# Output projection in three f16 products, alternating row halves and one-column norms in a two-block mixer kernel

## The chip, the cores and the metric

The kernel runs on one core of a Trainium2 chip. The metric is the device time of one execution in microseconds (us); the time of a kernel is the median of several runs. TensorE (PE) multiplies, ScalarE (ACT) applies functions, VectorE (DVE) and GpSimd (POOL) work elementwise, SyncE (SP) issues the transfers of the weights.

## The reference

Two blocks work on x (256 tokens, 1024 wide). What bears on this change is the first half of block 1:

```
p   = rms_norm(x) @ w_in                      # 2.8k columns
ssd = gated state-space mixer, 8 heads        # ends in a norm over 2 groups of 256 columns:
      y * rsqrt(mean(y*y) + eps) * g
rwk = RWKV7 mixer, 8 heads of 64 columns      # begins with a norm of every head's key:
      kk = kk / max(sqrt(sum(kk*kk)), 1e-12)
      # then a recurrence over the 256 tokens, here in 2 chunks of 128:
      # per chunk and head a triangular 128x128 system is solved
mix = concat(ssd, rwk)                        # 256 x 1024
h   = x + rms_norm(mix @ w_out)               # "out1", w_out is 1024 x 1024
```

Behind it come a gated FFN with a short convolution, and block 2: an HGRN2 and an attention mixer, a cross attention over a second input `mem`, a squared-ReLU MLP and a last norm.

## The kernel before

**Layout.** Activations lie transposed: 1024 features are 8 tiles of 128 partitions, and the 256 tokens are the columns. Weights come in chunks through a ring of four slots (4096 f32 per partition each) that SP fills ahead. A matmul takes 128x128 of the weights as its stationary operand and 256 columns of the activation.

**f32 or three f16 products.** Some weights are multiplied as they come, in f32 (w_in, L702; w_out, in `narrow`, L601). Others are "split": ACT writes 64 times the weight as f16 (`split_high`, L475), DVE writes what that leaves over as a second f16 (`split_low`, L484), and PE makes high x high, low x high and high x low (`product3`, L496). 64 is taken out again by the norm behind.

**Order.** Each engine runs a list written out by hand (the last 200 lines), and a step that needs another engine's result waits on that engine's semaphore: `mark` names a step, `at` is its count. So an engine that waits holds everything that stands behind in its list.

**RWKV norm.** DVE makes kk, ACT its squares (L1263), PE sums them over each head with a matmul that leaves each sum on all 64 partitions of the head (`pe_head_norm`, L1243, between tiles of the input projection at i == 19), ACT takes roots (L1268), and DVE runs a maximum, a reciprocal and five products over 128x1024 (`dve_rwkv_scaled`, L1319 to L1332), which make the operands AT, BT and KT. Behind it in DVE's list stands `dve_dt` (L844), the step size of the SSD mixer, which also needs ACT's exponential (L827); PE's turns of v (L1349) and their copies by ACT stand ahead of that exponential.

**SSD norm.** The same pattern over two groups, with roots on 128x256 (L1038) and two reciprocals (L1008). Then the solve begins; its first instruction on DVE is L1516.

**The solve** (`pe_rwkv_chunk`, `dve_rwkv_chunk`, `act_rwkv_chunk`, for chunks c = 0 and 1). Heads come as two groups g of four, group g on partitions 64g to 64g+63. `product` (L1384) multiplies with 64 rows: first all four heads of one group, then the other. The inverse of the triangle is grown in levels m = 2, 4, 8, 16, 32 (numbered n = 0 to 4). A level is: PE makes P (L1413), DVE masks it (L1538), PE makes dX (L1423, L1427), DVE adds it (L1546). A last step, P64 (PE L1437, DVE L1554, PE L1448), joins the halves of 64. Between the levels PE runs pieces of another job, the keys of the cross attention ("mem parts", `pe_mem_part`, L1155, 12 f16 matmuls each): parts 1 to 5 of a chunk stand at the end of levels 0 to 4. Their weights are split a quarter at a time, by ACT (`mem_high`, L1127) and DVE (`mem_low`, L1134), into two buffers in turn, so that

```
def mem_high(act, n):
    ...
        act.wait_ge(*at("mem quarter used", n - 2))
```

holds ACT until PE has made the second part of quarter n-2. Quarters 2, 3 and 4 thus wait for parts 1, 3 and 5, at the ends of levels 0, 2 and 4 of chunk 0; quarters 6 and 7 for those of levels 0 and 2 of chunk 1.

**End of the mixer.** `pe_rwkv_end`, `dve_rwkv_end` (L1663 to L1686) and `act_rwkv_end` make the output norm of RWKV in two halves, which DVE writes into `mix`; `narrow` runs out1 over the eight tiles of mix, the SSD's four first; ACT squares the result (L644), DVE sums (L529, L532), PE totals it (`norm_total`, L549). Meanwhile ACT and DVE split the first weights of the next steps (L475, L484), ACT ahead of and DVE behind its part of the norm.

Of the kernel before, what the change touches and what calls it, by code (L numbers as in the profile page):

```python
# [17 lines left out]
ALU = mybir.AluOpType  # L18
# [5 lines left out]
P = 128  # L24
# [272 lines left out]
def build(nc, w, out, known):  # L297

    with ExitStack() as ctx:
# [271 lines left out]

        def wide(pe, chunk, j, bank, half):
# [13 lines left out]
        def narrow(pe, name, ktiles, src, src_ready, label, free, order=None):  # L586
# [8 lines left out]
            def product(i, kk, m):  # L595
# [3 lines left out]
                last = i == order[-1] and kk == min(4, ktiles - 4 * i) - 1  # L599
                if not split:  # L600
                    return nc.tensor.matmul(out_, slot(name, "rows", i)[:, kk, cols], src[:, k, :], start=first,  # L601
                                            stop=last, skip_group_check=True)
# [5 lines left out]
            for i in order:  # L608
# [5 lines left out]
                for kk in range(n):  # L614
                    pe.wait_ge(*at(*src_ready(4 * i + kk)))
                    if split:
                        pe.wait_ge(*at("low", SPLIT_NO[(name, "rows", i)], kk))
# [67 lines left out]
        def pe_project1(pe):  # L685
            for i, (kind, j) in enumerate(TILE_OF):
# [174 lines left out]

        def pe_ssd(pe):
# [72 lines left out]
        def dve_ssd(dve):  # L935
# [70 lines left out]
            for g in range(2):  # L1006
                dve.wait_ge(*at("ssd group root", g))
                nc.vector.reciprocal(GT[:, 2 * g:2 * g + 2, :].rearrange("p a b -> p (a b)"),  # L1008
                                     zs[:, 2 * g, :]).then_inc(*mark("ssd_vector"))
                dve.wait_ge(*so_far("ssd_vector"))  # L1010
                for j in range(2):
                    i = 2 * g + j
                    nc.vector.scalar_tensor_tensor(mix[:, i, :], YS[:, i, :], par("ssd_norm", i),
                                                   GT[:, 2 * g:2 * g + 2, :].rearrange("p a b -> p (a b)"),
                                                   ALU.mult, ALU.mult).then_inc(*mark("ssd_vector", "mix1", i))

        def act_ssd(act):
# [11 lines left out]
            for g in range(2):  # L1029
                act.wait_ge(*at("ssd exponent", 1, g, 3))  # L1030
                nc.scalar.activation(EX[g], EX[g], ACT.Exp).then_inc(*mark("ssd_act", "ssd decays", 1, g))
            for g in range(2):
# [3 lines left out]
            for g in range(2):  # L1036
                act.wait_ge(*at("ssd group total", g))
                nc.scalar.activation(zs[:, 2 * g, :], banks[g][:, 0:T], ACT.Sqrt, bias=eps[:, 0:1],  # L1038
                                     scale=1.0 / 256).then_inc(*mark("ssd_act", "ssd group root", g))
# [8 lines left out]
        def pe_ssd_norm(pe):  # L1048
            for g in range(2):
                pe.wait_ge(*at("ssd squares", g))  # L1050
                pe.wait_ge(*at("ssd exponent", 0, 1, 3))
                for j in range(2):
                    mm = nc.tensor.matmul(banks[g][:, 0:T], ones, xbc[:, 2 * g + j, :], start=(j == 0), stop=(j == 1))
                mm.then_inc(*mark("ssd_pe", "ssd group total", g))
# [183 lines left out]
        def pe_head_norm(pe):  # L1238

            pe.wait_ge(*at("decay sigmoid", 3))  # L1240
            pe.wait_ge(*at("k squares"))
            for i in range(2):
                mm = nc.tensor.matmul(banks[6 + i][:, :], head_ones, flat(KSQ)[:, 512 * i:512 * i + 512],  # L1243
                                      start=True, stop=True)
                mm.then_inc(*mark("lora_pe", "k sums", i))
# [19 lines left out]
        def act_rwkv_exponentials(act):  # L1265
            for i in range(2):
                act.wait_ge(*at("k sums", i))
                nc.scalar.activation(flat(KSQ)[:, 512 * i:512 * i + 512], banks[6 + i][:, :], ACT.Sqrt).then_inc(  # L1268
                    *mark("rwkv_act", "k norms", i))
            act.wait_ge(*at("cumulative"))  # L1270
            nc.scalar.activation(flat(E1), flat(CS), ACT.Exp, scale=-DECAY_SCALE).then_inc(*mark("rwkv_act", "E1"))
            nc.scalar.activation(flat(E2), flat(CS), ACT.Exp, scale=DECAY_SCALE).then_inc(*mark("rwkv_act", "E2"))
            act.wait_ge(*at("cumulative before"))
            nc.scalar.activation(flat(E0), flat(E0), ACT.Exp, scale=-DECAY_SCALE).then_inc(*mark("rwkv_act", "E0"))
            act.wait_ge(*at("state exponent"))
# [39 lines left out]

        def dve_rwkv_scaled(dve):

            dve.wait_ge(*at("k norms", 1))
            nc.vector.tensor_scalar(flat(KSQ), flat(KSQ), 1e-12, None, ALU.max).then_inc(*mark("rwkv_vector"))  # L1319
            dve.wait_ge(*so_far("rwkv_vector"))  # L1320
            nc.vector.reciprocal(flat(KSQ), flat(KSQ)).then_inc(*mark("rwkv_vector"))
            dve.wait_ge(*so_far("rwkv_vector"))
            nc.vector.tensor_tensor(flat(KK), flat(KK), flat(KSQ), ALU.mult).then_inc(*mark("rwkv_vector", "kk unit"))
            dve.wait_ge(*so_far("rwkv_vector"))
            nc.vector.tensor_tensor(flat(BT), flat(KK), flat(A_), ALU.mult).then_inc(*mark("rwkv_vector"))
            dve.wait_ge(*so_far("rwkv_vector"))
            dve.wait_ge(*at("E2"))
            nc.vector.tensor_tensor(flat(BT), flat(BT), flat(E2), ALU.mult).then_inc(*mark("rwkv_vector", "BT"))
            dve.wait_ge(*at("E0"))
            nc.vector.tensor_tensor(flat(E0), flat(E0), flat(KK), ALU.mult).then_inc(*mark("rwkv_vector", "AT"))  # L1330
            dve.wait_ge(*so_far("rwkv_vector"))
# [4 lines left out]
        def pool_rwkv_prepare(pool):  # L1336
# [3 lines left out]
                *mark("rwkv_pool", "cumulative before"))  # L1340
            pool.wait_ge(*at("E1"))
# [10 lines left out]
        def pe_rwkv_turn(pe):  # L1352

            pe.wait_ge(*at("k norms", 1))
# [26 lines left out]
        def product(pe, g, c, bank, left, right):  # L1381
            for j in range(4):
                lo = 64 * g
# [1226 lines left out]
```

## Time and profile before

| | |
|---|---|
| median of 3 runs | 915.97 us (914.0 to 922.33) |
| the profiled execution | 916.34 us |
| its span in the profile | 914.5 us |
| mean granted clock of TensorE, share of full | 0.946 |
| PE busy | 868.2 us, 95% of the span |
| DVE busy | 586.8 us, 64% |
| ACT busy | 392.7 us, 43% |
| POOL busy | 69.3 us, 8% |

Busy counts instructions only, not waits; a share is the mean over the whole program. Times of rows are from the start of the span. Square brackets at a row's end hold the idle time of the engine ahead of it, and the engine that ended it.

### The profile page before, as it was taken

Reading aid. Unit: us, or ns where it says so; the run is one execution under the profiler, and the core shown is the slowest. Engines: PE = TensorE matmul, PEld = TensorE weight load, DVE = VectorE, ACT = ScalarE, POOL = GpSimd, SP = SyncE. Lnnn points to the kernel's source line nnn. Section 1 sums busy time; section 2 is a strip of 40 time slices with the busy share of each in tenths; the row PEclk is TensorE's granted clock in tenths of the full one; section 3 lists DMA queues with packets and bytes.
Section 4 is the critical chain, followed back from the end, with each engine's and each line's share of the span. In section 5 each row is a group of like instructions: output and inputs, shape, how many; then the busy total and the mean of one; then the engine's idle time right before and its main releaser. Section 6 shows DMA issues by size and latency. Waiting matters only on the chain.

```text
span 914.5 us, 15365 instructions
## 1 busy us (share of the span) xinstructions
PE 868.2 (95%) x6606; PEld 742.8 (81%) x6606; DVE 586.8 (64%) x858; ACT 392.7 (43%) x615; POOL 69.3 (8%) x89
## 2 busy tenths in 40 slices
PE   5999778998999999999999999999999999999997
PEld 4798666997995868888888687858887888888886
DVE  2779967344332868999985677655747558665442
ACT  4445441010002355666675476313445456564333
POOL 1131012100100010111110010000020020000000
PEclk9999976997998999999999999976999999999998
DMA  9770400020020272555558536500163705555201
GB/s 339 296 302 27 168 28 1 1 93 1 1 94 0 92 275 95 190 204 206 208 197 306 211 103 266 185 1 1 71 248 142 270 8 186 206 221 219 93 1 47
DMA packets 66484, 128.05 MB, mean 140 GB/s; under 512 B 3696, under 2 KB 27504, under 8 KB 66288
## 3 DMA queue, kind: packets, MB, share of 16 engines
q1 hardware_dynamic: 65104, 122.92, 37.2%
q0 software_dynamic: 592, 2.92, 0.8%
q8 instruction: 52, 0.85, 0.4%
q10 hardware_dynamic: 720, 1.23, 0.4%
q14 instruction: 16, 0.13, 0.0%
HBM read 126.01 MB, written 1.05 MB: 139 GB/s over the span
## 4 chain that ended last, share of the span: by engine, by line
PE 70%; DVE 20%; ACT 6%; issue 2%; DMA 1%; POOL 0%; DVEq 0%; SPq 0%; ACTq 0%
PE bank L496 18%; PE bank L604 17%; DVE arena L484 6%; PE bank L601 6%; DVE arena L1768 3%; PE bank L1856 3%; PE bank L1155 2%; PE bank L1423 2%; PE bank L1427 2%; PE bank L1413 2%; PE bank L702 2%; ACT arena L475 1%; PE bank L1384 1%; ACT hg L511 1%; DVE arena L808 1%
## 5 line engine op out<-in xcount | busy, mean ns | idle before, releaser
L484 DVE SCALAR_TENSOR_TENSOR arena<-ring,arena 128x1024 f16<-128x1024 f32 x194 | 229.3, 1229 | 75.7 <-ACT arena L475 75.4
L496 PE MATMUL bank<-hg,arena 128*128 128x256 f16 x2496 | 275.0, 273 | 0.9 <-DVE arena L484 0.9
L496 PEld LDWEIGHTS bank<-hg,arena 128*128 128x128 f16 x2496 | 243.2, 98 | 32.4 <-issue 2.4
L475 ACT ACTIVATE arena<-ring 128x1024 f16<-128x1024 f32 x194 | 191.9, 1045 | 85.8 <-PE bank L604 51.8
L604 PE MATMUL bank<-arena 128*128 128x256 f16 x1296 | 142.2, 273 | 0.2 <-DVE arena L484 0.2
L604 PEld LDWEIGHTS bank<-arena 128*128 128x128 f16 x1296 | 126.6, 98 | 15.5 <-issue 0.9
L601 PE MATMUL bank<-mix,ring 128*128 128x256 f32 x256 | 55.7, 379 | 1.1 <-ACT arena L1700 1.1
L601 PEld LDWEIGHTS bank<-mix,ring 128*128 128x128 f32 x256 | 48.5, 190 | 8.4 <-issue 1.9
L702 PE MATMUL bank<-hg,ring 128*128 128x256 f32 x224 | 50.8, 387 | 3.8 <-DMA ring<-in_w_in_dram 3.8
L702 PEld LDWEIGHTS bank<-hg,ring 128*128 128x128 f32 x224 | 43.4, 195 | 10.8 <-DMA ring<-in_w_in_dram 4.2
L511 ACT ACTIVATE hg<-h,params 128x256 f16<-128x256 f32 (+1 forms) x48 | 23.9, 498 | 56.4 <-DVE h L2184 42.8
L1768 DVE SCALAR_TENSOR_TENSOR arena<-arena,params 128x256 f32<-128x256 f32 x88 | 36.6, 478 | 0.7 <-ACT arena L1802 0.7
L1546 DVE TENSOR_TENSOR arena<-bank,arena 128x512 f32<-128x512 f32 x20 | 13.8, 692 | 31.1 <-PE bank L1427 31.1
L496 PE MATMUL bank<-xv,arena 128*128 128x256 f16 x288 | 32.1, 273 | 0.0
L496 PEld LDWEIGHTS bank<-xv,arena 128*128 128x128 f16 x288 | 28.0, 98 | 4.0 <-issue 0.8
L1413 PE MATMUL bank<-arena 128*128 128x64 f32 x160 | 22.9, 301 | 7.2 <-DVE arena L1526 7.2
L1413 PEld LDWEIGHTS bank<-arena 128*128 128x128 f32 x160 | 22.0, 219 | 8.4 <-DVE arena L1526 8.2
L1127 ACT ACTIVATE sqs<-ring 128x1024 f16<-128x1024 f32 x4 | 4.2, 1054 | 54.5 <-PE bank L1155 54.5
L2184 DVE SCALAR_TENSOR_TENSOR h<-bank,h 128x512 f32<-128x512 f32 x12 | 8.2, 686 | 30.2 <-PE bank L604 20.7
L1423 PE MATMUL bank<-arena 128*128 128x64 f32 x160 | 24.6, 303 | 0.0
L1427 PE MATMUL bank<-arena 128*128 128x64 f32 x160 | 24.5, 303 | 0.0
L1856 PE MATMUL bank<-arena,hg 128*128 128x512 f16 x96 | 23.9, 415 | 0.1
(348 smaller groups left out, 1080.1 us busy)
## 6 DMA issues: line engine op xcount, KB each, us to landing
ring<-in_w_in_dram SPq DMA_DIRECT2D x13, 2048.0 KB, 9.0
ring<-in_ffn_w_up_dram SPq DMA_DIRECT2D x22, 1024.0 KB, 7.4
ring<-in_w_ff_dram SPq DMA_DIRECT2D x8, 2048.0 KB, 8.9
ring<-in_w_ff_dram SPq DMA_DIRECT2D x16, 1024.0 KB, 6.5
ring<-in_ffn_w_down_dram SPq DMA_DIRECT2D x11, 1024.0 KB, 6.0
ring<-in_w_out_dram SPq DMA_DIRECT2D x8, 1024.0 KB, 6.2
ring<-in_w_xk_dram SPq DMA_DIRECT2D x2, 2048.0 KB, 11.9
ring<-in_w_xv_dram SPq DMA_DIRECT2D x2, 2048.0 KB, 7.7
```

The lines of the kernel that those rows point to most:

```text
L475: nc.scalar.activation(quarter(halves_of(chunk)[0], chunk, q), quarter(slot(*chunk), chunk, q), ACT.Copy, scale=W_SCALE).then_inc(*mark("w ...
L484: nc.vector.scalar_tensor_tensor(quarter(halves_of(chunk)[1], chunk, q), quarter(slot(*chunk), chunk, q), W_SCALE, quarter(halves_of(chunk ...
L496: mm = nc.tensor.matmul(out_, weight[a][:, k, cols], src[:, k, b, :], start=(first and i == 0), stop=(last and i == 2), skip_group_check=True)
L511: nc.scalar.activation(hg16[:, m, 0, :] if split else hg[:, m, :], src[:, m, :], ACT.Copy, scale=par(gain, m)).then_inc(*mark("norm_gained ...
L601: return nc.tensor.matmul(out_, slot(name, "rows", i)[:, kk, cols], src[:, k, :], start=first, stop=last, skip_group_check=True)
L604: mm = nc.tensor.matmul(out_, halves_of((name, "rows", i))[a][:, kk, cols], src[:, k, b, :], start=(first and n == 0), stop=(last and n == ...
L702: mm = nc.tensor.matmul(halves(b % 4)[:, i % 2, :], slot("w_in", kind)[:, k, j * P:(j + 1) * P], hg[:, k, :], start=(k == 0), stop=(k == K ...
L1413: mm = nc.tensor.matmul(banks[3 * g][:, 64 * j:64 * j + 64], st["LT"][:, j, :], x, start=True, stop=True)
L1423: mm = nc.tensor.matmul(banks[3 * g + 1][:, 64 * j:64 * j + 64], st["XT"][:, j, :], x, start=True, stop=True)
L1427: mm = nc.tensor.matmul(banks[3 * g + 1][:, 256 + 64 * j:320 + 64 * j], p[:, j, :], x, start=True, stop=True)
L1768: nc.vector.scalar_tensor_tensor(uacc[r][:, i, :], uraw[r][:, i, tap:tap + T], par("ffn_conv_w", 2 * FFT * tap + tile0 + i), uacc[r][:, i, :],
L1856: mm = nc.tensor.matmul(banks[b0 + c][:, :], hg16[:, k, b, c * C:(c + 1) * C], w_[a][:, k, :], start=(k == 0 and n == 0), stop=(k == KT - ...
```

## The change

1. **RWKV norm.** The sums of a head become one column each: `pe_head_sums` (8 matmuls with 2 columns, at tile i == 17) gives 128x16. ACT's root and DVE's maximum and reciprocal (`dve_head_rates`, behind k prime) work on 128x16. At i == 19 PE spreads them back with 16 matmuls against the identity; DVE multiplies from PSUM. The product of A and E2 goes from DVE to POOL.
2. **SSD norm.** The same: 8 one-column matmuls, root and reciprocal on 128x4, 4 matmuls that spread (`pe_ssd_rates`), DVE's scalings read PSUM. PE's solve waits for the last of them.
3. **Row halves.** `products` replaces `product`: head j of group 0, head j of group 1, next j.
4. **out1.** w_out is split into f16 during the solve, in eight rows of 128x1024: `out1_high` stands behind each `mem_high` in ACT's list, `out1_low` stands in DVE's. Rows 0 and 4 go to `hg`, the others into space of the ring that the row ahead left free. mix gets f16 halves too (`act_mix1_high`, `dve_mix1_low`, and in `dve_rwkv_end`), and `narrow` makes three f16 products for w_out.
5. The norm behind out1 takes another epsilon, as its sums now carry 64 squared. No transfer is added.

```diff
+        def out1_high(act, q):
+            if q % 4 == 0:
+                act.wait_ge(*at("chunk", CHUNK_NO[("w_out", "rows", q // 4)]))
+                act.wait_ge(*at("proj1", PBANKS - 1))
+            else:
+                act.wait_ge(*at("out1 weights low", q - 1))
+            nc.scalar.activation(out1_halves(q)[:, 0, :], out1_words(q), ACT.Copy, scale=W_SCALE).then_inc(
+                *mark("out1_weights_high", "out1 weights high", q))
+        def out1_low(dve, q):
+            dve.wait_ge(*at("out1 weights high", q))
+            nc.vector.scalar_tensor_tensor(out1_halves(q)[:, 1, :], out1_words(q), W_SCALE, out1_halves(q)[:, 0, :],
+                                           ALU.mult, ALU.subtract).then_inc(
+                *mark("out1_weights_low", "out1 weights low", q))
...
+                if name == "w_out":
+                    for n, (a, b) in enumerate(((0, 0), (1, 0), (0, 1))):
+                        mm = nc.tensor.matmul(out_, out1_halves(k)[:, a, cols], mix1_16[k][:, b, :],
+                                              start=(first and n == 0), stop=(last and n == 2), skip_group_check=True)
...
+                if i == 17:
+                    pe_head_sums(pe)
                 if i == 19:
                     pe_head_norm(pe)
...
-            for g in range(2):
-                dve.wait_ge(*at("ssd group root", g))
-                nc.vector.reciprocal(GT[:, 2 * g:2 * g + 2, :].rearrange("p a b -> p (a b)"),
-                                     zs[:, 2 * g, :]).then_inc(*mark("ssd_vector"))
...
+            nc.vector.reciprocal(group_rate, group_rate).then_inc(*mark("ssd_vector", "ssd group rates"))
...
+            for i in range(2):
+                dve.wait_ge(*at("k rates bank", i))
+                nc.vector.tensor_tensor(KK[:, 2 * i:2 * i + 2, :], halves(6 + i), KK[:, 2 * i:2 * i + 2, :],
+                                        ALU.mult).then_inc(*mark("rwkv_vector", *(("kk unit",) if i else ())))
...
+            pool.wait_ge(*at("k prime"))
+            nc.gpsimd.tensor_tensor(flat(BT), flat(A_), flat(E2), ALU.mult).then_inc(
+                *mark("rwkv_pool", "rate scaled"))
...
-        def product(pe, g, c, bank, left, right):
+        def products(c, i, left, right, label):
+
             for j in range(4):
-                lo = 64 * g
...
+                for g in range(2):
+                    lo = 64 * g
+                    mm = nc.tensor.matmul(quarters(3 * g + i)[:, j, :], left[lo:lo + 64, j, c * C:(c + 1) * C],
+                                          right[lo:lo + 64, j, c * C:(c + 1) * C], start=True, stop=True)
...
                 if n in (1, 3):
                     mem_low(dve, 4 * c + n // 2 + 2)
+                if n in (0, 2):
+                    out1_low(dve, 4 * c + n // 2)
...
+            out1_low(dve, 4 * c + 2)
             for g in range(2):
                 dve.wait_ge(*at("P64 bank", c, g))
...
+            out1_low(dve, 4 * c + 3)
+            if c:
+                dve_mix1_low(dve)
...
-            for n in range(4 * c + 2, 4 * c + 5):
-                mem_high(act, n)
+            for i in range(3):
+                mem_high(act, 4 * c + 2 + i)
+                out1_high(act, 4 * c + i)
+            out1_high(act, 4 * c + 3)
+            if c:
+                act_mix1_high(act)
...
-            norm_root(act, "post_mix", 0)
+            norm_root(act, "post_mix", 0, eps_column=3)
```

What the order of the instructions becomes, at three places. First ACT's list at the start of chunk 0's solve, before and after (L1127 and L1183 are `mem_high`, L587 is `out1_high`, L1188 and L1244 the last step ahead of the solve, L1593 and L1679 the copy of G behind the levels):

```order
L1188 ACTIVATE rcol<-bank 128x2
L1127 ACTIVATE mix<-ring 128x1024
L1127 ACTIVATE sqs<-ring 128x1024
L1127 ACTIVATE mix<-ring 128x1024
L1127 ACTIVATE sqs<-ring 128x1024
L1593 ACTIVATE arena<-bank 128x256 x2
```

```order
L1244 ACTIVATE rcol<-bank 128x2
L1183 ACTIVATE mix<-ring 128x1024
L1183 ACTIVATE sqs<-ring 128x1024
L587 ACTIVATE hg<-ring 128x1024
L1183 ACTIVATE mix<-ring 128x1024
L587 ACTIVATE ring<-ring 128x1024
L1183 ACTIVATE sqs<-ring 128x1024
L587 ACTIVATE ring<-ring 128x1024 x2
L1679 ACTIVATE arena<-bank 128x256 x2
```

Each row of w_out now stands behind a quarter of the keys' weights that waits for PE. Second, DVE's list in the first levels of chunk 0, before and after (L1134 and L1190 are `mem_low`, L1538 and L1614 mask P, L1546 and L1622 add dX, L592 is `out1_low`):

```order
L1134 SCALAR_TENSOR_TENSOR mix<-ring,mix 128x1024
L1538 TENSOR_TENSOR arena<-bank,consts 128x128x2 x2
L1546 TENSOR_TENSOR arena<-bank,arena 128x2x128x2 x2
L1538 TENSOR_TENSOR arena<-bank,consts 128x64x4 x2
L1546 TENSOR_TENSOR arena<-bank,arena 128x2x64x4 x2
L1134 SCALAR_TENSOR_TENSOR sqs<-ring,sqs 128x1024
```

```order
L1190 SCALAR_TENSOR_TENSOR mix<-ring,mix 128x1024
L1614 TENSOR_TENSOR arena<-bank,consts 128x128x2 x2
L1622 TENSOR_TENSOR arena<-bank,arena 128x2x128x2 x2
L592 SCALAR_TENSOR_TENSOR hg<-ring,hg 128x1024
L1614 TENSOR_TENSOR arena<-bank,consts 128x64x4 x2
L1622 TENSOR_TENSOR arena<-bank,arena 128x2x64x4 x2
L1190 SCALAR_TENSOR_TENSOR sqs<-ring,sqs 128x1024
```

`out1_low` of row 0 stands ahead of the mask of level 1, and row 1 in the same way ahead of that of level 3. Third, DVE's list in the RWKV norm, before and after (from the maximum on; L749 to L808 and L797 to L856 are the convolution of the SSD, L844 and L892 its step size):

```order
L808 SCALAR_TENSOR_TENSOR arena<-arena,params 128x256 x6
L1319 TENSOR_SCALAR mix<-mix 128x1024
L1321 RECIPROCAL mix<-mix 128x1024
L1323 TENSOR_TENSOR arena<-arena,mix 128x1024
L1325 TENSOR_TENSOR arena<-arena 128x1024
L1328 TENSOR_TENSOR arena<-arena 128x1024
L1330 TENSOR_TENSOR arena<-arena 128x1024
L1332 TENSOR_TENSOR arena<-arena 128x1024
L844 TENSOR_SCALAR arena<-arena 8x256
```

```order
L1389 TENSOR_SCALAR small<-small 128x16
L1391 RECIPROCAL small<-small 128x16
L797 SCALAR_TENSOR_TENSOR arena<-bank,rstd 128x2x256
L851 TENSOR_SCALAR arena<-arena,params 128x256 x2
L856 SCALAR_TENSOR_TENSOR arena<-arena,params 128x256 x6
L797 SCALAR_TENSOR_TENSOR arena<-bank,rstd 128x2x256
L851 TENSOR_SCALAR arena<-arena,params 128x256 x2
L856 SCALAR_TENSOR_TENSOR arena<-arena,params 128x256 x6
L1397 TENSOR_TENSOR arena<-bank,arena 128x512 x2
L1401 TENSOR_TENSOR arena<-arena 128x1024
L1403 TENSOR_TENSOR arena<-arena 128x1024
L1404 TENSOR_TENSOR arena<-arena 128x1024
```

The maximum and the reciprocal shrink and go ahead of the convolution, two instructions of half the size take the place of the first product, and one product has left the list.

## Rows read from the trace of the kernel before

**Rows 1.** The page's busy time, share of the span and instructions of each engine.

```profile
PE 868.2 (95%) x6606; PEld 742.8 (81%) x6606; DVE 586.8 (64%) x858; ACT 392.7 (43%) x615; POOL 69.3 (8%) x89
```

**Rows 2.** Timeline of the RWKV norm: start, duration, engine, line, operation, count, idle before.

```profile
84.87 1.88 PE L1243 MATMUL bank<-mix,consts 128*128 128x512 f32 x4
...
90.45 6.55 DVE L1321 RECIPROCAL mix<-mix 128x1024 f32<-128x1024 f32 x1
...
93.49 1.04 PE L1349 MATMUL bank<-consts,arena 128*128 128x128 f32 x8
...
97.58 0.42 ACT L827 ACTIVATE arena<-arena 8x256 f32<-8x256 f32 x1
...
103.09 0.27 DVE L844 TENSOR_SCALAR arena<-arena 8x256 f32<-8x256 f32 x1
...
114.58 2.08 PE L549 MATMUL bank<-ssum,consts 128*128 128x256 f32 x4 [5.37 <-DVE arena L814]
```

**Rows 3.** Timeline, one kind of DVE instruction without and with POOL beside it.

```profile
71.55 1.14 DVE L1282 TENSOR_SCALAR arena<-arena,params 128x256 f32<-128x256 f32 x4
...
76.85 2.35 POOL L1339 TENSOR_TENSOR arena<-arena 128x1024 f32<-128x1024 f32 x1 [10.30 <-DVE small L1306]
76.89 3.43 DVE L1311 TENSOR_SCALAR arena<-arena,params,small 128x256 f32<-128x256 f32 x4
```

**Rows 4.** Timeline from the SSD norm to the first steps of the solve.

```profile
140.96 1.75 DVE L1008 RECIPROCAL arena<-arena 128x256 f32<-128x256 f32 x1 [0.82 <-ACT arena L1038]
...
146.12 0.68 DVE L1516 TENSOR_TENSOR arena<-bank,consts 128x512 f32<-128x512 f32 x1
...
147.32 1.96 DVE L1522 TENSOR_TENSOR arena<-arena,consts 128x512 f32<-128x512 f32 x1
```

**Rows 5.** Timeline of PE with 64-row matmuls: two row halves meet, and L1384.

```profile
69.84 1.31 PE L1227 MATMUL bank<-arena 64*128 64x256 f32 x5
71.10 0.38 PE L1233 MATMUL bank<-arena 64*128 64x256 f32 x1
71.21 0.38 PE L1227 MATMUL bank<-arena 64*128 64x256 f32 x1
...
192.16 1.71 PE L1384 MATMUL bank<-arena 64*128 64x128 f32 x16
```

**Rows 6.** Timeline of chunk 0, end of level 2 and start of level 3.

```profile
176.44 1.47 PE L1155 MATMUL bank<-xk,mix 128*128 128x256 f16 x12
...
177.95 1.06 ACT L1127 ACTIVATE mix<-ring 128x1024 f16<-128x1024 f32 x1 [12.18 <-PE bank L1155]
178.79 0.43 DVE L1538 TENSOR_TENSOR arena<-bank,consts 128x256 f32<-128x256 f32 x1 [1.46 <-PE bank L1413]
...
179.48 1.06 PE L1423 MATMUL bank<-arena 128*128 128x64 f32 x8
```

**Rows 7.** Timeline of chunk 0, from the last level to the join.

```profile
191.80 0.89 DVE L1554 COPY arena<-bank 64x256 f32<-64x256 f32 x2 [1.23 <-PE bank L1437]
```

**Rows 8.** Timeline of PE at the start of chunk 1, first level.

```profile
216.86 1.11 PE L1413 MATMUL bank<-arena 128*128 128x64 f32 x8 [2.28 <-DVE arena L1526]
...
219.91 1.97 PE L1413 MATMUL bank<-arena 128*128 128x64 f32 x8 [1.95 <-DVE arena L1526]
```

**Rows 9.** Stretches there: span, busy PE PEld DVE ACT POOL, granted clock, DMA share, GB/s.

```profile
216.00:220.00 4.00, 1.20 (x9) 1.06 (x9) 3.97 (x6) 0.00 (x0) 0.00 (x0) 0.85 0.00 0
220.00:224.00 4.00, 4.00 (x19) 4.00 (x20) 0.62 (x2) 0.00 (x0) 0.00 (x0) 0.50 0.01 4
...
232.00:236.00 4.00, 4.00 (x36) 4.00 (x36) 1.40 (x3) 0.36 (x1) 0.53 (x1) 0.94 0.00 0
```

**Rows 10.** Timeline of out1 and the norm behind it.

```profile
296.84 27.86 PE L601 MATMUL bank<-mix,ring 128*128 128x256 f32 x128 [1.09 <-ACT arena L1700]
...
308.07 9.16 DVE L484 SCALAR_TENSOR_TENSOR arena<-ring,arena 128x1024 f16<-128x1024 f32 x8
...
326.21 1.10 PE L549 MATMUL bank<-ssum,consts 128*128 128x256 f32 x4 [0.21 <-DVE ssum L532]
```

More of the change, by code:

```diff
@@ L569, in column_rstd, with out1_words, out1_halves, act_mix1_high @@
             mm.then_inc(*mark("column_rstd", n, "column"))
+        def out1_words(q):
+            return ring[:, CHUNK_NO[("w_out", "rows", q // 4)] % RING, 1024 * (q % 4):1024 * (q % 4) + 1024]
+        def out1_halves(q):
+            kept = hg[:, q:q + 4, :].rearrange("p k t -> p (k t)") if q in (0, 4) else out1_words(q - 1)
+            return kept.bitcast(F16).rearrange("p (w n) -> p w n", w=2)
+        def out1_high(act, q):
[11 more added lines that the diff above has]
+                *mark("out1_weights_low", "out1 weights low", q))
+        ssd16 = out1_words(3).bitcast(F16).rearrange("p (k w t) -> p k w t", k=4, w=2)
+        mix1_16 = [ssd16[:, k] if k < 4 else mix16[:, k] for k in range(KT)]
+        def act_mix1_high(act):
+            act.wait_ge(*at("mix1", 3))
+            act.wait_ge(*at("out1 weights low", 3))
+            nc.scalar.activation(ssd16[:, :, 0, :], mix[:, 0:4, :], ACT.Copy).then_inc(*mark("mix1_high", "mix1 high", 3))
+        def dve_mix1_low(dve):
+            dve.wait_ge(*at("mix1 high", 3))
+            nc.vector.tensor_tensor(ssd16[:, :, 1, :], mix[:, 0:4, :], ssd16[:, :, 0, :], ALU.subtract).then_inc(
+                *mark("mix1_low", "mix1 low", 3))
+            for k in range(3):
+                same(("mix1 low", k), ("mix1 low", 3))
         def wide(pe, chunk, j, bank, half):
@@ L615, in narrow @@
                     pe.wait_ge(*at(*src_ready(4 * i + kk)))
+                    if name == "w_out":
+                        pe.wait_ge(*at("out1 weights low", 4 * i + kk))
                     if split:
@@ L1035, in act_ssd @@
                     *mark("ssd_act", "ssd squares", g))
[L1036 to L1039, printed above, removed]
+            act.wait_ge(*at("ssd group total"))
+            nc.scalar.activation(group_rate, banks[0][:, 0:4], ACT.Sqrt, bias=eps[:, 0:1],
+                                 scale=1.0 / 256).then_inc(*mark("ssd_act", "ssd group root"))
         def pool_ssd(pool):
@@ L1265, in act_rwkv_exponentials @@
         def act_rwkv_exponentials(act):
[L1266 to L1269, printed above, removed]
+            act.wait_ge(*at("k sums"))
+            nc.scalar.activation(head_rate, banks[6][:, 0:16], ACT.Sqrt).then_inc(*mark("rwkv_act", "k norms"))
             act.wait_ge(*at("cumulative"))
-            nc.scalar.activation(flat(E1), flat(CS), ACT.Exp, scale=-DECAY_SCALE).then_inc(*mark("rwkv_act", "E1"))
             nc.scalar.activation(flat(E2), flat(CS), ACT.Exp, scale=DECAY_SCALE).then_inc(*mark("rwkv_act", "E2"))
@@ L1439, in pe_rwkv_chunk @@
                 mm.then_inc(*mark("solve_pe", "P64 bank", c, g))
-            for g in range(2):
-                product(pe, g, c, 3 * g + 1, KT_, AT_).then_inc(*mark("solve_pe", "AK bank", c, g))
+            products(c, 1, KT_, AT_, "AK bank")
             fill(11)
@@ L1450, in pe_rwkv_chunk @@
                 mm.then_inc(*mark("solve_pe", "dXT64 bank", c, g))
-            for g in range(2):
-                if c == 0 and g == 0:
-                    pe.wait_ge(*at("RT"))
-                product(pe, g, c, 3 * g, KT_, RT_).then_inc(*mark("solve_pe", "RK bank", c, g))
+            if c == 0:
+                pe.wait_ge(*at("RT"))
+            products(c, 0, KT_, RT_, "RK bank")
             fill(12)
@@ L1701, in act_rwkv_end @@
                                      scale=1.0 / RW_HD).then_inc(*mark("rwkv_end_act", "variance root", i))
+            for i in range(2):
+                act.wait_ge(*at("mix1 product", i))
+                nc.scalar.activation(mix16[:, 4 + 2 * i:6 + 2 * i, 0, :], Y[:, 2 * i:2 * i + 2, :], ACT.Copy).then_inc(
+                    *mark("mix1_high", "mix1 high", 4 + 2 * i))
         def hidden16(tiles):
```

111 lines of the change are left out of this document (70 added, 41 removed).

## The prediction, written before the change was run

> **What bounds the kernel now.** I read the page's busy table first, then timelines of the stretches that the diff touches, then the clock in short stretches. PE is busy for 95% of the span [rows 1], so time comes off where PE's own work shrinks, where PE waits, or where its clock changes; work taken from DVE, ACT or POOL counts only by a wait of PE that it ends. PE waits at three places near the change: 5.37 us for DVE ahead of the norm total of `mem` [rows 2], behind which the same four-matmul sum takes 2.08 us where it takes 1.10 behind out1 [rows 2, 10]; at the start of each chunk's solve for DVE's first operands [rows 4, 8]; and in the levels for DVE's mask, where DVE in its turn waits for PE (1.46 us [rows 6]): there neither is early, and what is put between them is paid.
>
> The clock has two levels. In the stretch 216 to 220 PE was idle for 2.28 and 1.95 us close together, from 220 the granted clock was 0.50 (1.2 GHz), and it had not fully come back in the stretch from 232 [rows 8, 9]; eight matmuls took 1.97 us in place of 1.06 [rows 6, 8]. An idle of 1.09 us ahead of out1 left the clock at 2.4 GHz: 27.86/128 = 0.218 us a matmul [rows 10].
>
> The sum is made against the profiled execution, 916.34 us (span 914.5 and 1.84 around it, which nothing here touches); the median of the runs shown is 0.37 lower.
>
> **RWKV norm (term 1, -4.9).** DVE loses the wide reciprocal, 6.55 [rows 2], a maximum of about 0.7 and five products of some 1.2: all of the stretch 89.73 to 103.09, 13.4 us. It gets two products of 128x512 from PSUM (0.69 each by L1516's kind [rows 4]), three of 1.22 and two of 128x16, some 0.2 each, together 5.4. It is ready for the step size 8 us earlier. But that step (L844) waits for ACT's exponential, which ended at 97.58 + 0.42 = 98.0 [rows 2] behind PE's turns of v. PE itself gets later: 8 sums and 16 spreads of at most 1.04/8 = 0.13 each, 3.1, less the 1.88 of before [rows 2], and their longer chain through DVE, which I put at 0.5 for the weight loads and 0.9 for the wait: +2.6. So the step size comes at 100.6 and not 103.09, -2.5. The same shift reaches PE's idle of 5.37, of which DVE is the cause; shorter, it should leave the clock up, as 1.09 did: I credit 2.4 for the sums behind it at full and not half clock (the four alone are 2.08 - 1.10 = 0.98 [rows 2, 10]). Bounds: -2 (neither the clock nor more than half of the shift) to -5. The cover is DVE's 5 us of slack ahead of the exponential. POOL's product can eat it: four DVE instructions took 3.43 beside a POOL product and 1.14 without [rows 3], so 2.3 for each product that falls on DVE's work; two of them would use up 4.6 of the 5 and leave the sum.
>
> **SSD norm (term 2, -1.4).** Two reciprocals of 1.75 [rows 4] become one of 128x4, about 0.2, but a matmul, its wait and the scalings from PSUM now stand ahead of PE's first product of the solve: I take nothing for that part. L1522 took 1.96, where its kind takes 0.68 [rows 4]; POOL ran beside it. That POOL work no longer meets it: -1.3, and 0.1 for the rest. Bounds 0 (the spread costs what the reciprocals gave) to -2.8 (both).
>
> **Row halves and stalls in the solve (term 3, +4.8).** Gains first. L1384 in one order of the halves takes 1.71 for 16 [rows 5]. Where two halves happened to meet, the second instruction started 0.11 after the first, and in one half they start some (1.31 - 0.38)/4 = 0.23 apart [rows 5]: they overlap. Six calls on the path (three products in each of two chunks) lose 0.85 of 1.71 each, one of them in a half clock where it is 1.2: -5.5. The other end is 0: no row shows a whole call in the new order.
>
> What the Trainium skill says here (TensorE: Matmul & The Clock Gate, Part 3: Packing small matmuls) is that matmuls at different row positions run side by side, at start-to-start of a few ns; the row's 0.11 us is more than that but on its side, and by the rule the term would be the -5.5, without it 0, which is a rival below.
>
> Now the stalls, from the end of a level with a quarter that waits [rows 6]. PE ends the mem part at 177.91; only then may ACT's `mem_high` start (177.95, 1.06). Before, nothing urgent hung on it. Now `out1_high` stands behind it in ACT's list, 0.96 by eight such in 7.7 us, till 179.97; `out1_low` on DVE, 9.16/8 = 1.14 [rows 10], till 181.15; and only behind that stands the mask of the next level, which ran at 178.79 [rows 6] and now begins some 2.4 later. PE has 0.2 to 0.3 of slack; its dX, 179.48 before, waits until 181.7: 2.2 us. Queued behind DVE's wait are both masks, behind these dX, the adds and the next level, so all of it is paid. It comes at levels 1 and 3 of chunk 0 (2.2 each) and of chunk 1 (1.6, where ACT is released a little earlier against DVE, and 2.2). Ahead of P64 of chunk 0 the row of w_out waits in the same way behind quarter 4, and the copy of 191.80 [rows 7] ends at 195.4: dXT64 is 2.1 late. Chunk 1 has no quarter left there. Sum 2.2 x 3 + 1.6 + 2.1 = 10.3; less 5.5 gives +4.8; bounds +4.8 and +10.3.
>
> What could cover a stall is a mem part that PE makes meanwhile; but the parts stand at the ends of levels and are what is waited for. The rest of `out1_low` (behind RK, and in chunk 1 ahead of P64) lies in DVE's waits, at nothing; if that cover failed, 1.14 each.
>
> **Clock after the stalls (term 4, +14.8).** A solve level is thin work, and idles of 2.28 and 1.95 took the clock to a half for more than ten microseconds [rows 8, 9]; each stall is of that size. In a level at half clock, four groups of eight matmuls cost 1.97 - 1.06 = 0.91 more each, 3.6, and a mem part 1.3 more (1.47 doubled, less its fixed tail); about 1.2 of this lies before the fall: 3.7 a stall. Four of five pay it (one falls in a stretch that is at half already): 14.8. Bounds: 0, if single idles of 2.2 are too little, and 22, five stalls with 4.4 each. I take the upper middle because the two idles of [rows 8] are the nearest rows there are, in length and kind.
>
> **out1 (term 5, -3.0).** 64 f16 triples of 3 x 0.109 (from 1.47 = 11 x 0.109 + 0.27 [rows 6]) are 20.96 where f32 took 27.86 [rows 10]; -6.9 if PE alone set the end. But DVE's norm now has two subtractions more (0.7 each, some with a wait for ACT's high), so its eight `split_low`, 9.16 from 308.07 before [rows 10], run from about 310.3 to 319.5, and the sum of squares stands behind them in its list: a copy, 0.43, and three adds paced by ACT bring the norm total to 322.0, and not 326.2: -4.2. PE is idle for some 3 us ahead of it, as the values it may run there are fewer than fit; if the clock falls, what stands behind loses some 1.2. Bounds -6.9 and -2.
>
> Sum: 916.34 - 4.9 - 1.4 + 4.8 + 14.8 - 3.0 = 926.6.
>
> **Rivals.**
> R1, the stalls come but the clock stays: term 4 is 0, 911.8. For it: 1.09 us left the clock up [rows 10], a stall is one idle and not two, with 2 to 3 levels between. Against it: rows 8 and 9, and that the levels around are thin.
> R2, no stall shows: ACT's high copies are done before DVE comes to the mask, or PE's work between hides them; then terms 3 and 4 are -5.5 and 0: 916.34 - 4.9 - 1.4 - 5.5 - 3.0 = 901.5. For it: ACT is idle for 12 us ahead of each quarter [rows 6]. Against it: that idle is spent waiting for PE, and the row of w_out stands behind that wait in the list.
> R3, the alternated halves run one behind the other: this part of the change doesn't do what it is for, and term 3 is +10.3: 932.1. For it: the row shows a single meeting of two halves, with other shapes. It decides against the kernel once the stalls cost more than the norms and out1 give, 9.3 us.
>
> **How the numbers follow.** The forecast has 0.48 (its own range 917 to 934, from terms 3 and 4), R1 0.24, R2 0.14, R3 0.14. The range 904 to 937 leaves out about half of R2 and the upper tail of R3, some 0.15 together. About 1%, 9.2 us, is what a measurement of this kernel can tell from no change: under 906.8 is faster, over 925.1 slower. Faster: most of R2 and a little of R1, 0.16. Slower: 0.27 of the forecast's 0.48 (its middle lies just past the bound) and most of R3, 0.40. The same: the rest of the forecast and of R1, 0.44.
>
> **What would show it.** Right: DVE's step size at about 100.6 and PE no longer idle for 5 us ahead of the sum of `mem`; DVE idle ahead of the masks of levels 1 and 3 with ACT's `out1_high` as the releaser, PE idle of about 2.2 behind it, then PE at half clock; the 16 matmuls of a `products` call in 0.85 to 0.9; out1 in about 21 us of PE. Wrong: masks of those levels that wait for PE alone, or the clock at 2.4 GHz through the levels (R1), or 1.7 us for a `products` call (R3); a solve that starts later than before would refute term 2.

## The result and the profile after

The changed kernel takes 937.27 us (median of 4 runs, 934.41 to 939.49), the kernel before 915.08 beside it: 1.0223 times as long, 95% interval 1.0159 to 1.0288. It is slower, as forecast, but by 22 us where the forecast said 10; the median lies 0.3 above the upper end of the range, and the ratio laid on the 916.34 that the sum starts from gives 936.8, just inside it. The profiled execution took 935.21 us, span 933.4, mean granted clock 0.931 (0.946 before). In the medians below, two executions far longer than all others of their kernel are left out (2561.83 us with the high copies first, 1223.62 with the RWKV norm alone); with them the two medians would be 898.93 and 916.64.

The page's busy table of the changed kernel, engine by engine, answers to [rows 1]:

```profile
PE 876.3 (94%) x6730; PEld 750.1 (80%) x6730; DVE 589.6 (63%) x868; ACT 401.2 (43%) x624; POOL 71.2 (8%) x90
```

PE is busy for 8.1 us more although out1 alone costs it 6.7 less (from 319.26 to 340.38, 21.1 for 27.86): many of the same instructions take longer. Where the time goes is read from the starts of the same steps on PE in the two timelines (us from the span's start):

| step on PE | before | after | after less before |
|---|---|---|---|
| second half of the SSD's output products | 133.26 | 128.89 | -4.4 |
| first product of the solve | 141.54 | 140.64 | -0.9 |
| first P, chunk 0 | 150.60 | 147.03 | -3.6 |
| P of level 3, chunk 0 | 177.75 | 179.95 | +2.2 |
| P of level 4 | 184.36 | 193.24 | +8.9 |
| P64, chunk 0 | 191.09 | 200.13 | +9.0 |
| first P, chunk 1 | 216.86 | 229.08 | +12.2 |
| P64, chunk 1 | 258.31 | 282.13 | +23.8 |
| out1 | 296.84 | 319.26 | +22.4 |
| norm total behind out1 | 326.21 | 344.92 | +18.7 |
| norm total of the next norm | 346.69 | 368.22 | +21.5 |
| end of the span | 914.5 | 933.4 | +18.9 |

The 2.6 that come back at the end come from the stages behind, which the change doesn't touch.

The RWKV norm in the timeline of the changed kernel (start, duration, engine, line, operation, count, idle before); it answers to [rows 2, 3]:

```profile
83.83 2.36 POOL L1416 TENSOR_TENSOR arena<-arena 128x1024 f32<-128x1024 f32 x1 [3.26 <-ACT arena L1341]
83.90 4.80 DVE L851 TENSOR_SCALAR arena<-arena,params 128x256 f32<-128x256 f32 x2
...
86.14 2.41 POOL L1419 TENSOR_TENSOR arena<-arena 128x1024 f32<-128x1024 f32 x1
...
101.55 0.28 DVE L892 TENSOR_SCALAR arena<-arena 8x256 f32<-8x256 f32 x1 [1.25 <-ACT arena L875]
...
113.04 1.13 PE L549 MATMUL bank<-ssum,consts 128*128 128x256 f32 x4 [0.30 <-DVE arena L862]
```

Two DVE instructions last as long as the two products of POOL beside them, 4.80 against 2.36 + 2.41; they end, and DVE still waits for ACT's exponential. The step size comes at 101.55, PE's idle of 5.37 is 0.30, and the four matmuls take 1.13 where they took 2.08. That of VectorE and GpSimd, where both need the port pair that they share, one stands still for the whole instruction of the other is what the Trainium skill states (SBUF — State Buffer, Who interferes with whom), and these rows bear it out.

The SSD norm there, against [rows 4]:

```profile
136.74 2.05 PE L1108 MATMUL bank<-consts,small 128*128 128x128 f32 x8
...
138.84 1.66 DVE L1060 SCALAR_TENSOR_TENSOR mix<-mix,params,bank 128x256 f32<-128x256 f32 x4 [2.29 <-PE bank L1108]
140.64 3.78 PE L1463 MATMUL bank<-arena 64*128 64x128 f32 x32 [1.84 <-DVE mix L1060]
```

The spread takes 2.05 at half clock, DVE waits 2.29 for it, PE then 1.84 for all four scalings. Before, PE's first products began beside the reciprocals. So of the 4.4 only 0.9 is left at the first product; at the first P, which waits for DVE in both kernels, it is 3.6 again.

The start of level 3 in chunk 0, against [rows 6] (L1211 is the mem part, L1183 `mem_high`, L587 and L592 the high and low of w_out, L1614 the mask, L1501 and L1505 dX, L1491 P):

```profile
178.64 1.47 PE L1211 MATMUL bank<-xk,mix 128*128 128x256 f16 x12
...
180.15 1.06 ACT L1183 ACTIVATE mix<-ring 128x1024 f16<-128x1024 f32 x1 [16.68 <-PE bank L1211]
181.12 1.04 ACT L587 ACTIVATE ring<-ring 128x1024 f16<-128x1024 f32 x1
182.19 1.23 DVE L592 SCALAR_TENSOR_TENSOR ring<-ring 128x1024 f16<-128x1024 f32 x1 [2.65 <-ACT ring L587]
183.33 0.75 DVE L1614 TENSOR_TENSOR arena<-bank,consts 128x256 f32<-128x256 f32 x2
183.80 1.97 PE L1501 MATMUL bank<-arena 128*128 128x64 f32 x8 [1.95 <-DVE arena L1614]
185.56 1.91 PE L1505 MATMUL bank<-arena 128*128 128x64 f32 x8
...
193.24 2.08 PE L1491 MATMUL bank<-arena 128*128 128x64 f32 x16
```

Each row begins as the one above ends: part, `mem_high`, `out1_high`, `out1_low`, mask, dX. And the eight matmuls behind the idle of 1.95 take 1.97, not 1.06. The same in stretches of 4 us (busy PE, PEld, DVE, ACT, POOL; granted clock):

```profile
176.00:180.00 4.00, 4.00 (x39) 3.88 (x38) 1.38 (x2) 0.00 (x0) 1.05 (x2) 1.00 0.01 4
180.00:184.00 4.00, 2.05 (x19) 1.91 (x18) 1.81 (x3) 2.00 (x2) 0.00 (x0) 0.92 0.00 0
184.00:188.00 4.00, 4.00 (x20) 4.00 (x20) 0.57 (x2) 0.00 (x0) 0.00 (x0) 0.50 0.00 0
188.00:192.00 4.00, 4.00 (x21) 3.63 (x21) 1.28 (x3) 0.00 (x0) 0.00 (x0) 0.50 0.00 0
```

Half of the matmuls in the same busy time: a PE that is "busy" at 0.50 does half the work. The five idles for w_out are 1.20, 1.95 (levels 1 and 3), 1.71 (P64), and 1.26, 1.96 in chunk 1, 8.1 in all. From dX to the next level's P the four stalled levels take 8.2, 9.4, 8.2 and 9.4, where it was 4.9 (179.48 to 184.36 for level 3): 15.8 more, behind the idles and on top of them.

The row halves and the end of out1, against [rows 5, 10]:

```profile
212.42 1.16 PE L1463 MATMUL bank<-arena 64*128 64x128 f32 x16
...
222.83 2.06 PE L1463 MATMUL bank<-arena 64*128 64x128 f32 x32 [0.88 <-ACT arena L1689]
...
332.88 9.17 DVE L484 SCALAR_TENSOR_TENSOR arena<-ring,arena 128x1024 f16<-128x1024 f32 x8 [0.26 <-ACT arena L475]
...
344.92 2.05 PE L549 MATMUL bank<-ssum,consts 128*128 128x256 f32 x4 [3.25 <-DVE ssum L532]
346.76 11.14 PE L1230 MATMUL bank<-arena,xk 128*128 128x512 f16 x42
```

16 alternated matmuls take 1.16 in place of 1.71, and 32 of two calls in a row 2.06 in place of 3.50 (at 209.66 before). PE is done early with out1 and with the six matmuls of the values (the next step of the cross attention) that stand ahead of the total, waits 3.25 for DVE's sums behind the eight lows, and then runs the total and the first part of the other values at half clock (0.50 from 344 to 350; 2.05 and 11.14 in all, where before they took 1.10 and 9.23).

### The profile page after: what moved, and what is told of

Its sections match the earlier page's. It is cut to its first block, busy times and chain, and to the rows that moved or that the text cites. A ratio compares the mean times of both kernels' runs of the same rounds, so it can differ in the third digit from the quotient of the medians.

```text
span 933.4 us, 15643 instructions
## 1 busy us (share of the span) xinstructions
PE 876.3 (94%) x6730; PEld 750.1 (80%) x6730; DVE 589.6 (63%) x868; ACT 401.2 (43%) x624; POOL 71.2 (8%) x90
## 4 chain that ended last, share of the span: by engine, by line
PE 72%; DVE 17%; ACT 7%; issue 3%; DMA 1%; POOL 0%; DVEq 0%; SPq 0%; ACTq 0%
PE bank L496 19%; PE bank L648 16%; DVE arena L484 7%; PE bank L748 5%; PE bank L1211 3%; PE bank L645 3%; PE bank L1505 3%; PE bank L1501 3%; DVE arena L1866 3%; PE bank L1954 2%; ACT arena L475 2%; PE bank L1491 1%; PE bank L1463 1%; PE bank L1230 1%; ACT hg L511 1%
## 5 line engine op out<-in xcount | busy, mean ns | idle before, releaser
L1622 DVE TENSOR_TENSOR arena<-bank,arena 128x512 f32<-128x512 f32 x20 | 13.8, 692 | 43.9 <-PE bank L1505 43.9
L1501 PE MATMUL bank<-arena 128*128 128x64 f32 x160 | 29.9, 348 | 6.4 <-DVE arena L1614 6.4
L1501 PEld LDWEIGHTS bank<-arena 128*128 128x128 f32 x160 | 27.9, 262 | 6.9 <-DVE arena L1614 6.9
L1505 PE MATMUL bank<-arena 128*128 128x64 f32 x160 | 31.1, 359 | 0.0
L1183 ACT ACTIVATE sqs<-ring 128x1024 f16<-128x1024 f32 x4 | 4.2, 1054 | 61.5 <-PE bank L1211 61.5
L1491 PE MATMUL bank<-arena 128*128 128x64 f32 x160 | 23.1, 304 | 7.2 <-DVE arena L1602 7.2
L1491 PEld LDWEIGHTS bank<-arena 128*128 128x128 f32 x160 | 22.7, 224 | 8.3 <-DVE arena L1602 8.0
L1505 PEld LDWEIGHTS bank<-arena 128*128 128x128 f32 x160 | 29.3, 273 | 0.0
L645 PE MATMUL bank<-mix,ring 128*128 128x256 f32 x128 | 27.8, 379 | 0.0
```

The lines of the kernel that those rows point to most:

```text
L1491: mm = nc.tensor.matmul(banks[3 * g][:, 64 * j:64 * j + 64], st["LT"][:, j, :], x, start=True, stop=True)
L1501: mm = nc.tensor.matmul(banks[3 * g + 1][:, 64 * j:64 * j + 64], st["XT"][:, j, :], x, start=True, stop=True)
L1505: mm = nc.tensor.matmul(banks[3 * g + 1][:, 256 + 64 * j:320 + 64 * j], p[:, j, :], x, start=True, stop=True)
```

## The experiments

**The high copies first.** ACT makes each row of w_out ahead of the quarter of the keys that waits for PE:

```diff
             for i in range(3):
+                out1_high(act, 4 * c + i)
                 mem_high(act, 4 * c + 2 + i)
-                out1_high(act, 4 * c + i)
             out1_high(act, 4 * c + 3)
```

> The changed kernel with each high copy of w_out ahead of the key quarter that waits for TensorE, instead of behind it. Theory S (VectorE's row of w_out waits for ScalarE, which waits for TensorE's mem part; the five idles of TensorE, 1.20, 1.95, 1.71, 1.26 and 1.96 us in the trace of the changed kernel, and the half clock behind them are its price): the idles ahead of the dX of levels 1 and 3 and of dXT64 go, the levels run at full clock, out1 starts 24 to 28 us earlier, time 908 to 914. Rival W (the work that was added to VectorE in the levels, 1.22 each, is itself the cost, whoever it waits for): at most 3 us come back, 932 to 937. Rival C (the idles go, 8.1 us, but the clock falls anyway because the levels are thin): 927 to 931.

Measured: 898.31 us (896.84 to 907.96; 0.9787 times the kernel before, 0.9739 to 0.9835), below the 908 to 914 of theory S. A profile of an execution of its own:

> The kernel of a1_high_first once more for a profile of an undisturbed execution. Theory S: at the ends of levels 0 and 2 VectorE's row of w_out starts right behind its last add, the masks of levels 1 and 3 wait for TensorE's P again, dX follows P without an idle of a microsecond or more, and the granted clock is 1.00 from level 1 to the end of chunk 0; time 896 to 908. If the clock still falls in the levels there, the gain came from elsewhere.

It took 907.59. Its timeline at the start of level 3, and the clock over that stretch:

```profile
178.55 1.47 PE L1211 MATMUL bank<-xk,mix 128*128 128x256 f16 x12
...
179.36 1.22 DVE L592 SCALAR_TENSOR_TENSOR ring<-ring 128x1024 f16<-128x1024 f32 x1
...
180.90 0.42 DVE L1614 TENSOR_TENSOR arena<-bank,consts 128x256 f32<-128x256 f32 x1 [0.33 <-PE bank L1491]
...
181.59 1.06 PE L1501 MATMUL bank<-arena 128*128 128x64 f32 x8
```

```profile
180.00:184.00 4.00, 4.00 (x39) 4.00 (x38) 1.84 (x4) 2.00 (x2) 0.00 (x0) 1.00 0.00 0
184.00:188.00 4.00, 4.00 (x39) 3.87 (x38) 2.90 (x5) 0.00 (x0) 0.00 (x0) 1.00 0.00 0
```

The low now runs beside the mem part, the mask waits for PE again, and the clock stays up. The same work with the two copies in the other order is 39 us faster than the changed kernel: rival W falls. Nothing took the place of the idle here, so the levels are as thin as before, and still the clock is 1.00 in level 3: that speaks against rival C. In this execution the half clock from the solve's start, which the kernel before also has, lasted until level 2, so that level 1 ran slowly though it had no stall (the expectation had 1.00 there); that may be why it is one of the slower ones.

**The stalls filled.** The waits stay, and PE multiplies constants in them:

```diff
                 fill(1 + 2 * n)
+                if n in (1, 3):
+                    for r in range(9):
+                        nc.tensor.matmul(halves(2)[:, 0, :], ident, consts[:, 0:256], start=True, stop=True)
```

and the same ahead of dXT64 in chunk 0.

> The changed kernel, its waits as they are, with nine f32 matmuls on constants, some 2 us, put on TensorE in each of the five stalls (their sums go to an unused part of PSUM). If the half clock behind a stall follows from TensorE's idle (theory S): the dX of levels 1 and 3 still come 2 us late or a little more, but at 1.06 and not 1.91 us a group; 19 of the 22 us come back less what the filling adds, time 917 to 923. Rival C (the clock falls because the levels are thin, whatever fills the stall): 935 to 940.

Measured: 921.71 us (917.37 to 928.05). Level 3 of chunk 0 in its timeline (L1497 is the filling, L1504 dX):

```profile
178.23 4.10 PE L1497 MATMUL bank<-consts 128*128 128x256 f32 x18
178.73 1.22 DVE L592 SCALAR_TENSOR_TENSOR ring<-ring 128x1024 f16<-128x1024 f32 x1 [2.65 <-ACT ring L587]
...
182.17 1.00 PE L1504 MATMUL bank<-arena 128*128 128x64 f32 x8
183.01 1.06 PE L1508 MATMUL bank<-arena 128*128 128x64 f32 x8
```

The filling is 18 instructions of 0.23 and twice as long as meant, so dX comes even later than it must. Yet PE does 5 x 4.10 = 20.5 us of useless work and the kernel is 15.6 us faster than the changed one, as dX runs at 1.06. That separates the two prices: with the wait kept and the idle filled, the half clock behind the stalls is gone too, and rival C falls.

**Parts alone.** The row halves in the kernel before:

> The kernel before with the alternating row halves alone. By the trace of the changed kernel 16 of these matmuls take 1.16 us and not 1.71 at full clock: six calls on the path, 0.55 each, 3.3, and the first products of the two chunks up to 2 more: 910 to 912. If what they save is waited for elsewhere (VectorE's masks of the same products): within 1.5 of the kernel before, 914 to 916. If they overlapped fully as the prediction took (0.85 each): 908.

Measured 910.98 us (0.9903, 0.9868 to 0.9939). In its profile out1 starts 2.45 earlier than before (294.39 against 296.84); the other half of its gain comes in the stages behind, which this part doesn't touch. The RWKV norm in the kernel before, timed and then profiled:

> The kernel before with the compact RWKV norm alone. Theory: the SSD stage starts 4.4 earlier, as in the trace of the changed kernel, and keeps it to the solve: 910 to 911.5. Rival (a wait further on, for ScalarE or for transfers, takes it back): 914 to 916.

> The kernel of b2_rwkv_norm once more for a profile. Its median was that of the kernel before, so the 4.4 us by which the SSD stage is early must have been given back. Theory G (given back to the clock: the solve starts about 4 earlier, but a stretch behind it runs at 1.2 GHz that ran at 2.4 before, or starts its half clock elsewhere): solve starts at 137 to 138 and the gain shrinks by rows whose durations double. Rival (given back to a wait): the solve starts at 140 to 141.5, with a wait of DVE or ACT ahead that the kernel before doesn't have.

916.30 (910.08 to 918.33; 0.9963, 0.9929 to 0.9997), and 916.49 in the profiled execution. Five of the eleven timed executions lie at 910 to 913, six at 916 to 918; the profiled one belongs to the second group, and what the first did wasn't seen. There the solve starts at about 137 (141.54 before) and is still 4.1 early at the first P of chunk 1, 212.81. Then (L1436 is P, L1446 dX):

```profile
217.63 1.91 PE L1446 MATMUL bank<-arena 128*128 128x64 f32 x8
...
227.02 3.51 PE L1436 MATMUL bank<-arena 128*128 128x64 f32 x16
230.32 1.92 PE L1446 MATMUL bank<-arena 128*128 128x64 f32 x8
...
239.60 1.90 PE L1436 MATMUL bank<-arena 128*128 128x64 f32 x16
```

Level 1 runs at half clock too, where in the kernel before the clock was back at its start, 233.46: P of level 2 comes at 239.60 against 238.35. In this execution the gain was given back to the clock, not to a wait. The SSD norm in the kernel before:

> The kernel before with the compact SSD norm alone. By the trace of the changed kernel, from the end of the SSD's output products (136.8 before, 132.5 after) to the first P of the solve it is 13.8 before and 14.6 after, in spite of 0.8 that the row halves give there: this part alone costs about 1.6, 916.5 to 919. The prediction's term 2 (-1.4) would be 914 to 916.

916.61 (908.96 to 919.74; 0.9977, 0.9943 to 1.0011): the time doesn't decide. In its profile the first P comes at 153.96, 3.4 later than before, but the clock is back by the first dX, and the P of level 1 is 3.3 earlier than before, 161.24. Last, all parts but out1:

> The changed kernel with the output projection as before (f32, no split of w_out in the solve): norms and row halves alone. Theory S puts the whole loss on the split's place in the lists: no stall and no half clock in the levels, 903 to 909, faster than the kernel before by 1% or so. If norms or row halves themselves cost time in the changed kernel: 916 or more.

905.74 (904.64 to 912.48; 0.9892, 0.9831 to 0.9954), as theory S has it.

**What is left.** Three versions, each built on the one ahead; first the SSD's rates in PSUM bank 2, and the solve no longer behind the scalings:

```diff
-                mm = nc.tensor.matmul(quarters(1)[:, n, :], group_rate[:, n:n + 1].broadcast_to([P, P]), ident,
+                mm = nc.tensor.matmul(quarters(2)[:, n, :], group_rate[:, n:n + 1].broadcast_to([P, P]), ident,
...
-                pe.wait_ge(*at("mix1", 3))
+                pe.wait_ge(*at("ssd group root"))
```

> The kernel of a1_high_first with the SSD rates spread into another PSUM bank and the solve's first products no longer behind VectorE's four scalings. If term 2 failed because the solve waits for spread and scalings (1.84 us of idle ahead of the first product): first product 1.5 to 2 earlier against the end of the SSD's products, time 1 to 2 below that of a1_high_first, 896 to 898 at the median. If the place doesn't matter, because VectorE comes to the first masks no earlier: the same, 899.

896.98 (896.30 to 898.53): the first product comes at 137.74, 6.3 behind the end of the SSD's products (131.48) where it was 8.2 in the changed kernel, as expected. In the time its gain of 1.3 over the median ahead is smaller than the scatter of that kernel. Then the sums ahead of the last two lows:

```diff
-            for n in (SPLIT_FROM["w_xv_2"], SPLIT_1):
-                split_low(dve, n, range(4))
+            split_low(dve, SPLIT_FROM["w_xv_2"], range(4))
+            split_low(dve, SPLIT_1, (0, 1))
             norm_sum(dve, "post_mix")
+            split_low(dve, SPLIT_1, (2, 3))
```

> The kernel of a3_rates_bank2 with VectorE's sums of squares behind out1 ahead of the last two split lows. If term 5 fell short because the sums stand behind eight lows: TensorE's idle of 3.15 to 3.25 ahead of the norm total goes, the total takes 1.10 and the values behind it 9.2 in place of 11.1 to 11.3: 4 to 5 less than a3_rates_bank2. If the sums wait for ScalarE anyway: 1 or less.

898.82 (893.41 to 901.37): in the time the gain can't be seen. In the timeline it is there, in part: the idle is 1.28, and the clock stays up.

```profile
310.66 1.10 PE L549 MATMUL bank<-ssum,consts 128*128 128x256 f32 x4 [1.28 <-DVE ssum L532]
311.60 9.23 PE L1230 MATMUL bank<-arena,xk 128*128 128x512 f16 x42
```

The two profiles show where it goes: at the total of the next norm this version is 3.35 ahead of the one before (331.14 against 334.49), at 519.25 it is still 3.34 ahead, and at 595.36 nothing is left; between, in a stage that it doesn't touch, its clock was 0.86 from 567 to 583, where the version before had 1.00 in the same steps. The executions differ by 8 us. Last, PE kept busy in the waits around the solve's start, with the constants of above (`busy(bank, count)`):

```diff
+                    if c == 1 and g == 0:
+                        busy(1, 10)
                     pe.wait_ge(*at("ssd mt", c, g))
...
+                busy(1, 3 - g)
                 pe.wait_ge(*at("ssd squares", g))
...
+                    if n == 0 and (c or g):
+                        busy(2, 8)
                     pe.wait_ge(*at("X", c, g, n))
```

> The kernel of a5_sums_first with f32 matmuls on constants (into unused PSUM) in TensorE's waits of the SSD's end and of the first P of each chunk, where a stretch at half clock began in every trace so far. If that half clock too follows from idle: the stretches at 0.50 from 136 on and at the start of chunk 1 shrink or go, 5 to 12 less than a5_sums_first, and the scatter of 10 us between executions gets smaller. If it doesn't: the same or 1 to 3 more.

888.29 us (887.56 to 893.26): 0.9692 times the kernel before, 0.9656 to 0.9727, and the fastest of all. Its stretches at the solve's start and in chunk 1, which in the kernel before were at 0.50 (from 144 to 164, and from 220 on [rows 9]):

```profile
136.00:140.00 4.00, 3.90 (x48) 3.58 (x49) 2.75 (x7) 2.06 (x3) 0.86 (x1) 1.00 0.01 4
140.00:144.00 4.00, 1.32 (x13) 1.00 (x10) 3.96 (x5) 0.00 (x0) 3.33 (x5) 1.00 0.00 0
144.00:148.00 4.00, 4.00 (x23) 3.59 (x22) 3.78 (x5) 0.00 (x0) 0.00 (x0) 1.00 0.00 0
...
204.00:208.00 4.00, 4.00 (x24) 3.62 (x23) 3.52 (x6) 0.00 (x0) 0.00 (x0) 1.00 0.00 0
```

## Why the prediction was right in direction and short in size

The forecast said slower and leaned on the right mechanism, but its chances had "the same" (0.44) a little ahead of "slower" (0.40). In the profiled execution it is short by 8.6 (18.9 where it said 10.3), above all in terms 4, 2 and 5.

**Term 1 (RWKV norm, -4.9): held, at -4.4.** The shift of the step size was 1.5 and not 2.5 (101.55 for a forecast of 100.6), but the sums behind run at full clock and gave 2.9 and not 2.4. POOL's two products cost DVE 4.1 (4.80 where two such instructions take 0.74), where 4.6 was priced, inside its cover.

**Term 2 (SSD norm, -1.4): wrong in sign.** The step that failed is "I take nothing for that part" for the spread and the scalings. From the end of the SSD's products to the first P it is 14.6 (132.5 to 147.03) where it was 13.8, with 0.8 of the row halves in it: some +1.6. The 1.3 of L1522 came (its successor takes 0.68), so spread and scalings cost about 3. The prediction looked at DVE's reciprocals and not at PE's first product, which had begun beside them and now begins behind the scalings; without that wait it came 1.9 earlier (137.74, above).

**Term 3 (row halves and stalls, +4.8): right as a sum, both parts too large.** The stalls are where they were put and go by the chain that was worked out, but 8.1 and not 10.3; a call by itself saves 0.55 at full clock and not 0.85, so the six save some 3 and not 5.5. The 0.85 is what the second of two calls in a row saves (16 more take 0.90 where they took 1.79). The Trainium skill's rule that such matmuls run side by side (TensorE: Matmul & The Clock Gate, Part 3: Packing small matmuls) is borne out by that second call, and would have given more than a call by itself does.

**Term 4 (clock behind the stalls, +14.8): the mechanism held, the term was too small.** The four stalled levels alone give 15.8, and behind the stall at P64 the clock fell as well: from dXT64 to the step behind the mem part it is 6.4 (204.07 to 210.51) where it was 4.0 (193.80 to 197.83), though the row halves should save time there. That makes 18.2: all five paid, so "four of five" was the slip, and a stalled level cost 3.95 on average and not 3.7.

**Term 5 (out1, -3.0): -0.9.** The sums behind the lows and PE's 3 us of idle came as forecast (-3.7 at the norm total), but the half clock behind it cost 2.8 and not 1.2, as it lasted for some 6 us, over the total (2.05 against 1.10) and the first part of the 42 matmuls of the values (11.14 against 9.23).

**Rivals.** R1 (clock stays) and R2 (no stall) fall by the rows of level 3, R3 (the halves don't overlap) by 1.16 for 16. The first two experiments take away the wait and the idle one at a time. Between the two profiled executions, 935.21 and 907.59, lie 27.6 us. Up to out1 it is 24.2 (319.26 and 295.05): 8.1 of idle, and 16.1 that are left for the clock behind it; the other 3.4 lie in stages that both kernels share. The 11 us more of the medians (937.27 and 898.31) lie for the most part between executions of the same kernel with the high copies first, and its profile shows one place for them, the half clock that lasted through level 1; that the others were faster there is likely, but not shown.

## What to carry to other kernels

Work that is moved into another engine's idle time must not stand behind a wait there: an idle engine that is waiting has no free time for what is behind the wait in its list. Ask of each moved instruction what the one ahead of it waits for, and who waits for the one behind it. In a stage of small matmuls, price a new idle of TensorE at the clock that follows, not at its length: here 8 us of idle brought some 18 more, and useless matmuls in the waits made the kernel faster.

## What the runs showed of the hardware that was not expected

A single idle of TensorE, behind a stretch at full clock, was enough for the fall: 1.95 and 1.96 us ahead of dX of level 3 in the two chunks, 1.71 ahead of dXT64 (its 16 matmuls took 1.97, not 1.14). In level 1 it was 1.20 us (the first eight matmuls behind it took 1.10, the second eight 1.69, the next 1.91), but there the clock had come back only in the P ahead of the idle. The length of the idle alone doesn't decide it: 1.09 ahead of out1 left the clock up [rows 10], and so did 2.68 ahead of the first P in the last version, where the wait behind it was filled (1.00 from 140 to 148, above). With the RWKV norm alone even 3.67 ahead of the first P left it up for eight matmuls (1.10 at 145.81), and it fell in the 1.95 behind them. What else decides is not shown.

The scatter of one kernel goes with the clock, though not in step: of the executions of the kernel before beside the first experiments, 910.51 us had a mean clock of 0.954, 913.91 had 0.957, and 922.72 had 0.937.

Alternated row halves of 64 run 1.47 times as fast as one half behind the other in a call of 16 (1.71/1.16) and 1.70 times in 32 in a row (3.50/2.06): the second 16 take half (0.90 for 1.79), and what is short of that is lost once in either.
